# Six of eleven x tiles loaded in both layouts, six x buffers, roots on GpSimd, masks as 16-bit patterns

### What is the reference?

```python
def reference(x, positions, attn_norm_gain, w_in, q_norm_a, k_norm_a, sinks_a,
              q_norm_b, k_norm_b, w_out, mlp_norm_gain, w_up, w_down):
    cos, sin = rope_tables(positions)
    h = x
    hn = rms_norm(h, attn_norm_gain[layer])
    proj = hn @ w_in[layer]                       # 1024 -> 2304 columns
    qa, ka, va, qb, kb, vb = jnp.split(proj, SPLITS, axis=-1)
    ...
    qa = apply_partial_rope(rms_norm(qa, q_norm_a[layer]), cos, sin)   # the same for ka, qb, kb
    ...
    oa, _ = banded_attention(...)                 # window 128, sinks
    ob = dilated_attention(qb, kb, vb)            # patterns (128,1), (512,4), (2048,16)
    mix = jnp.concatenate([oa, ob], axis=-1)
    h = h + mix @ w_out[layer]
    hn = rms_norm(h, mlp_norm_gain[layer])
    h = h + jnp.square(jax.nn.relu(hn @ w_up[layer])) @ w_down[layer]
    return h
```

### What does the change do?

Tiles 5 to 10 come twice, by rows (for the squares) and by columns (for the projections), from a new input that the host lays out; ScalarE and VectorE split the columns from SBUF, and TensorE does not transpose them. The ring of x buffers has six places, one of them `v_b`, two of them `mix`. The x roots go from VectorE to GpSimd in batches cut otherwise. The angles, their sines and the table change stand first of all steps. The near and A masks arrive as bfloat16 patterns and are not cast. `rot` gets a buffer of its own.

```diff
-X_RING = 3
-X_BATCHES = ((0, 2), (2, 4), (4, 6), (6, 9), (9, TILES))
+X_BATCHES = ((0, 1), (1, 3), (3, 5), (5, 8), (8, TILES))
+TURNED = LOCAL_TILES
+X_LOADS = [("rows", j) for j in range(TURNED)] + [(k, j) for j in range(TURNED, TILES) for k in ("columns", "rows")]
+X_RING = 6
...
-    steps = [("weigh", w) for w in range(6)] + [("tables",)]
...
+    steps = [("angles",), ("rope",), ("tables",), ("weigh", 0), ("weigh", 1)]
+    steps += [("scale", 0), ("scale", 1), ("begin", 0), ("begin", 1), begin, ("warm",), ("chunk", 0, 0), ("warm",)]
+    steps += [("piece", 0), ("piece", 1), rest, ("warm",), ("squares", 0), turn_x(1)[0], ("chunk", 0, 1)]
+    steps += [turn_x(1)[1], ("x_inv", 0), ("weigh", 2)]
+    steps += [("chunk", 1, 0)] + turn_x(2) + [("read", 0), ("squares", 1), ("squares", 2), ("x_inv", 1), ("chunk", 1, 1)]
+    steps += [("chunk", 2, 0)] + turn_x(3) + [("read", 1), ("weigh", 3), ("piece", 2), ("chunk", 2, 1)]
+    steps += [("chunk", 3, 0)] + turn_x(4) + [("read", 2), ("squares", 3), ("squares", 4), ("x_inv", 2), ("chunk", 3, 1)]
+    steps += [("chunk", 4, 0), ("read", 3), ("weigh", 4), ("weigh", 5), ("piece", 3), ("chunk", 4, 1), ("read", 4)]
...
-            for k in range(4):
-                g[2 * k + 1] += turn_x(7 + k) + [("squares", 7 + k)]
+            for k, j in enumerate(range(TURNED, TILES)):
+                g[2 * k + 1].append(("x_split", j))
+                g[2 * k + 2].append(("squares", j))
             g[0].append(("piece", 4))
-            g[2] += [("piece", 5), ("rope",), ("tables",)]
+            g[2].append(("piece", 5))
             g[3].append(("constants",))
-            g[4].append(("x_inv", 3))
-            for k, at in enumerate((14, 16)):
-                g[at].append(("masks", k))
-            g[8].append(("x_inv", 4))
+            g[7].append(("x_inv", 3))
+            g[13].append(("x_inv", 4))
...
+        rot = sb("rot", [P, 2, 8 * ROPE_HALF])
...
+        x_ring = [probs[k][:, 0:D] for k in range(PROBS)] + [mix[:, t, :] for t in range(Q_TILES)]
+        x_ring.append(v_b[:, 1].rearrange("p t n -> p (t n)")[:, 0:D])
...
+            def load_x(*load):
+                n = X_LOADS.index(load)
+                if n >= X_RING:
+                    kind, j = X_LOADS[n - X_RING]
+                    if kind == "rows":
+                        sp.wait_ge(x_sumsq, j + 1)
+                    else:
+                        sp.wait_ge(x_lo_done, j - TURNED + 1)
+                    if j < TURNED:
+                        sp.wait_ge(t_done, use["turn_x", j, 1] + 1)
...
+            load_x("rows", 3)
+            load_x("rows", 4)
             load_w(3)
+            load_x("columns", 5)
+            load_x("rows", 5)
             load_w(4)
+            load_x("columns", 6)
             load_w(5)
+            load_x("rows", 6)
...
+            for j in range(7, TILES):
+                load_x("columns", j)
+                load_x("rows", j)
+            sp.dma_start(near[:], near_mask.bitcast(BF16)).then_inc(masks_landed, 16)
+            sp.dma_start(a_rows[:], a_mask.bitcast(BF16)).then_inc(masks_landed, 16)
...
+            def split_x(j):
+                x_arrived(act, "columns", j)
+                columns = x_tile("columns", j).rearrange("p (k n) -> p k n", n=P)
+                nc.scalar.activation(xT_hi[:, j, :, :], columns, ACT.Copy).then_inc(x_hi_done, 1)
...
+            def x_inverse(b):
+                cols = slice(*X_BATCHES[b])
+                var, root, tmp = x_var[:, cols], x_root[:, cols], x_tmp[:, cols]
+                pool.wait_ge(x_sumsq, X_BATCHES[b][1])
+                nc.gpsimd.tensor_scalar(var, x_ss[:, cols], 1.0 / D, EPS, ALU.mult, ALU.add).then_inc(x_var_done, 1)
+                pool.wait_ge(x_root_done, b + 1)
+                link(nc.gpsimd.tensor_tensor(tmp, root, root, ALU.mult))
+                link(nc.gpsimd.tensor_tensor(tmp, tmp, var, ALU.mult))
+                link(nc.gpsimd.tensor_scalar(tmp, tmp, -0.5, 1.5, ALU.mult, ALU.add))
+                nc.gpsimd.tensor_tensor(x_inv[:, cols], tmp, root, ALU.mult).then_inc(x_inv_done, 1)
...
+            def split_x(j):
+                dve.wait_ge(x_hi_done, j - TURNED + 1)
+                columns = x_tile("columns", j).rearrange("p (k n) -> p k n", n=P)
+                nc.vector.tensor_tensor(xT_lo[:, j, :, :], columns, xT_hi[:, j, :, :].bitcast(F32), ALU.subtract) \
+                    .then_inc(x_lo_done, 1)
...
-                if kind == "kv_a" or (kind == "kv_b" and u == 0 and t >= CHUNKS_A):
+                if kind == "kv_a":
                     freed(pe, ("turn_x", t, half))
+                elif kind == "kv_b" and u == 0 and t >= TURNED:
+                    pe.wait_ge(x_lo_done, t - TURNED + 1)
```

More of the change, by code:

```diff
@@ L231, in turn_x @@
         return [("turn_x", j, 0), ("turn_x", j, 1)]
-    steps = [("weigh", w) for w in range(6)] + [("tables",)]
[L234 to L247, removed]
+    begin, rest = turn_x(0)
+    steps = [("angles",), ("rope",), ("tables",), ("weigh", 0), ("weigh", 1)]
[6 more added lines that the diff above has]
+    steps += [("chunk", 4, 0), ("read", 3), ("weigh", 4), ("weigh", 5), ("piece", 3), ("chunk", 4, 1), ("read", 4)]
     halves = 2 * CHUNKS_U
@@ L331, in turn_uses, with split_phase @@
     return {s: n for n, s in enumerate(s for s in steps if s[0].startswith("turn_"))}
-def split_phase(nc, x, positions, attn_gain, w_in, w_out, mlp_gain, w_up, w_down, head_gains, sinks, own_mask,
+def split_phase(nc, x, x_columns, positions, attn_gain, w_in, w_out, mlp_gain, w_up, w_down, head_gains, sinks, own_mask,
                 near_mask, a_mask, ident, w_hi, w_lo, xT_hi, xT_lo, h, proj_ps, s_ps, up_ps):
@@ L377, in split_phase @@
         sq = sb("squares", [P, 8, HD])
-        last_out = slice(HEADS_A * HD + 2 * (UNITS - 1) * HD, HEADS_A * HD + 2 * UNITS * HD)
-        rot = [mix[:, t, last_out] for t in range(Q_TILES)]
+        rot = sb("rot", [P, 2, 8 * ROPE_HALF])
         cos = sb("cos", [P, TILES, ROPE_HALF])
@@ L389, in split_phase @@
         neg_sink = sb("neg_sink", [P, HEADS_A])
-        x_ss, x_var, x_ln, x_root, x_inv, x_tmp, x_tm2 = (
-            sb(f"x_{k}", [P, TILES]) for k in ("ss", "var", "ln", "root", "inv", "tmp", "tm2"))
+        x_ss, x_var, x_ln, x_root, x_inv, x_tmp = (
+            sb(f"x_{k}", [P, TILES]) for k in ("ss", "var", "ln", "root", "inv", "tmp"))
         g_ss, g_var, g_ln, g_root, g_inv, g_tmp = (sb(f"g_{k}", [P, NORMS, 8]) for k in
@@ L397, in split_phase @@
         turns = sq[:].rearrange("p h d -> p (h d)")[:, 0:TILES * ROPE_HALF].rearrange("p (t d) -> p t d", d=ROPE_HALF)
-        near_raw = v_b[:, 1].rearrange("p t n -> p (t n)")[:, 0:NEAR_W]
-        a_raw = mix[:, 1, 0:a_mask.shape[1]]
+        x_ring = [probs[k][:, 0:D] for k in range(PROBS)] + [mix[:, t, :] for t in range(Q_TILES)]
+        x_ring.append(v_b[:, 1].rearrange("p t n -> p (t n)")[:, 0:D])
         junk = pT[:].rearrange("p b n -> p (b n)")
@@ L409, in split_phase @@
         consts_ready = sem("consts_ready")
-        masks_landed, masks_ready = sem("masks_landed"), sem("masks_ready")
+        masks_landed = sem("masks_landed")
+        x_hi_done, x_lo_done = sem("x_hi_done"), sem("x_lo_done")
         w_landed = [sem(f"w_landed{b}") for b in range(STAGES_1)]
@@ L417, in split_phase @@
         x_sumsq, x_var_done, x_ln_done, x_root_done = (sem(f"x_{k}_done") for k in ("sumsq", "var", "ln", "root"))
-        x_link, x_inv_done = sem("x_link"), sem("x_inv_done")
+        x_inv_done = sem("x_inv_done")
         proj_done, raw_out, v_out = sem("proj_done"), sem("raw_out"), sem("v_out")
@@ L460, in freed, with x_tile, x_arrived @@
             eng.wait_ge(t_free[tu % 2], tu // 2 + 1)
-        def x_tile(j):
-            return probs[j % X_RING][:, 0:D]
+        def x_tile(*load):
+            return x_ring[X_LOADS.index(load) % X_RING]
+        def x_arrived(eng, *load):
+            n = X_LOADS.index(load)
+            eng.wait_ge(x_landed[n % X_RING], 16 * (n // X_RING + 1))
         def last_turn(gi):
@@ L574, in _ @@
         def _(sp):
[L575 to L580, removed]
+            def load_x(*load):
+                n = X_LOADS.index(load)
+                if n >= X_RING:
[6 more added lines that the diff above has]
+                        sp.wait_ge(t_done, use["turn_x", j, 1] + 1)
+                kind, j = load
+                sp.dma_start(x_tile(*load), x[j] if kind == "rows" else x_columns[j - TURNED]) \
+                    .then_inc(x_landed[n % X_RING], 16)
             def load_w(w):
@@ L592, in _ @@
                     sp.dma_start(stage[:, w, cols], w_in[w][:, cols]).then_inc(w_sems[w], 16)
-                sp.dma_start(x_tile(0)[:, cols], x[0][:, cols]).then_inc(x_sem, 16)
-            load_x(1)
-            load_x(2)
+                sp.dma_start(x_tile("rows", 0)[:, cols], x[0][:, cols]).then_inc(x_sem, 16)
+            load_x("rows", 1)
+            load_x("rows", 2)
             load_w(2)
-            load_x(3)
+            load_x("rows", 3)
```

(58 more changed lines are left out.)

### What did one profiled run look like?

How to read it: one execution, slowest core, us unless ns; L and a number is a source line. 1 busy time by engine, 2 the same in 40 slices (tenths; PEclk the granted TensorE clock), 3 DMA queues, 4 the chain that set the end, 5 groups by cost and what they waited for, 6 DMA issues and landing times. The chain is left out here.

```text
span 519.3 us, 9599 instructions; the slowest of 8 cores (516.1 to 519.3 us)
## 1 busy us (share of the span) xinstructions
PE 495.8 (95%) x3667; PEld 466.7 (90%) x3667; DVE 311.8 (60%) x608; ACT 250.7 (48%) x472; POOL 131.6 (25%) x260
## 2 busy tenths in 40 slices
PE   7979999989999899999998999999999999999996
PEld 7878998989999899989998798898899899899985
DVE  2587758586446773477857655465655555555553
ACT  3577744545336352356554443355454554544450
POOL 1311499580833715335404300000000000000000
PEclk9999999999999999999999999999999999999999
DMA  6565602120002110022230041176656655665622
GB/s 164 201 178 164 213 1 82 45 80 22 21 0 82 43 42 1 1 81 83 82 103 22 2 162 42 44 264 184 198 163 201 187 180 179 195 194 167 203 80 82
DMA packets 17469, 57.59 MB, mean 111 GB/s; under 512 B 2832, under 2 KB 2832, under 8 KB 17424
## 3 DMA queue, kind: packets, MB, share of 16 engines
q1 hardware_dynamic: 17424, 56.97, 34.7%
HBM read 55.92 MB, written 1.05 MB: 110 GB/s over the span
## 5 line engine op out<-in xcount | busy, mean ns | idle before, releaser
L1059 PE MATMUL proj_ps<-w_hi,xT_hi 128*128 128x256 f32 x456 | 133.2, 292 | 3.5 <-DVE v_a L891 1.9
L1061 PE MATMUL proj_ps<-w_hi,xT_lo 128*128 128x256 f32 x456 | 128.8, 283 | 0.0
L1060 PE MATMUL proj_ps<-w_lo,xT_hi 128*128 128x256 f32 x456 | 128.8, 282 | 0.0
L1278 DVE TENSOR_TENSOR w_lo<-w_stage,w_hi 128x1024 fp32r<-128x1024 f32 x60 | 73.5, 1226 | 31.5 <-ACT w_hi L1255 31.5
L1059 PEld LDWEIGHTS proj_ps<-w_hi,xT_hi 128*128 128x128 f32 x456 | 87.0, 191 | 4.9 <-issue 2.5
L1060 PEld LDWEIGHTS proj_ps<-w_lo,xT_hi 128*128 128x128 f32 x456 | 87.1, 191 | 0.2
L1061 PEld LDWEIGHTS proj_ps<-w_hi,xT_lo 128*128 128x128 f32 x456 | 87.0, 191 | 0.0
L1255 ACT ACTIVATE w_hi<-w_stage 128x1024 fp32r<-128x1024 f32 x60 | 63.2, 1054 | 30.3 <-PE s_ps L1327 28.6
L1176 PE MATMUL up_ps<-xT_hi,w_hi 128*128 128x256 f32 (+1 forms) x272 | 76.6, 282 | 0.5 <-PEq L347 0.3
L1178 PE MATMUL up_ps<-xT_hi,w_lo 128*128 128x256 f32 (+1 forms) x272 | 76.5, 281 | 0.0
L1177 PE MATMUL up_ps<-xT_lo,w_hi 128*128 128x256 f32 (+1 forms) x272 | 76.5, 281 | 0.0
(11 more groups left out here) (130 smaller groups left out, 931.2 us busy)
## 6 DMA issues: line engine op xcount, KB each, us to landing
w_stage<-w_up_in SPq DMA_DIRECT2D x32, 512.0 KB, 4.0
w_stage<-w_down_in SPq DMA_DIRECT2D x32, 512.0 KB, 4.6
w_stage<-w_in_in SPq DMA_DIRECT2D x16, 512.0 KB, 4.4
probs<-x_in SPq DMA_DIRECT2D x10, 512.0 KB, 5.2
w_stage<-w_out_in SPq DMA_DIRECT2D x8, 512.0 KB, 3.4
w_stage<-w_in_in SPq DMA_DIRECT2D x4, 256.0 KB, 7.2
own_rows<-x_in SPq DMA_DIRECT2D x2, 512.0 KB, 5.7
layer_out<-y SPq DMA_DIRECT2D x4, 256.0 KB, 2.2
```

Source lines behind the costliest of these rows:

```text
L1059: nc.tensor.matmul(out, xT_hi[:, t, k, :], hi[:, :, k, :], start=(k == 0), stop=False)
L1060: nc.tensor.matmul(out, xT_hi[:, t, k, :], lo[:, :, k, :], start=False, stop=False)
L1061: ins = nc.tensor.matmul(out, xT_lo[:, t, k, :], hi[:, :, k, :], start=False, stop=(k == KT - 1))
L1278: nc.vector.tensor_tensor(w_lo[:, slot, :], stage[:, k % STAGES_2, :], w_hi[:, slot, :].bitcast(F32), ALU.subtract).then_inc(w_lo_done, 1)
```

### What were the times without the change?

| | before |
|---|---|
| median of 3 runs | 523.04 us |
| the profiled execution | 521.1 us |
| its span on the slowest core (core 2) | 519.3 us |
| spans of all cores | 516.1 to 519.3 us |
| TensorE (PE) busy | 495.8 us, 95% |
| VectorE (DVE) busy | 311.8 us, 60% |
| ScalarE (ACT) busy | 250.7 us, 48% |
| GpSimd (POOL) busy | 131.6 us, 25% |
| DMA moved | 57.59 MB, mean 111 GB/s |

### What happened to the run time?

The edit cost 1.9% of the run time.

The kernel became slower: 530.89 us (median of 4 runs, 529.79 to 532.69) against 522.70 us for the kernel before on the same chip, a ratio of 1.0186, 95% interval 1.016 to 1.0212.

The account below looks back on a forecast made before the run. Up to about 110 us TensorE was taken as the bound; at most about 11 us of transposes and waits would go, less new waits, net about 7.5 us, giving 515.5 us, between 511.5 and 519.8.

Parts of the forecast that it names:

- two batches of roots would stand between the head norms: On GpSimd, busy from 60 to 90 us: TensorE was to wait 1 to 2 us more for the rotated heads.
- piece 3 of the weights: Rounded a chunk later, estimated to cost 1 us in front of the first q chunk.
- what TensorE no longer does: Transposes of tiles 5 to 10 vanish: 0.96 us of TensorE per tile, 5.8 us for six tiles.
- the waits that should go: TensorE's waits before about 110 us: some 2.3 us for xT_lo ahead of vanished transposes, and 1.9 us for v_a.
- new waits: 1 us for late weights, 0.5 to 1 for first chunks' reads behind roots, 1 to 2 for GpSimd's rotated heads.
- TensorE's wait of 1.9 us for v_a: Blamed on first roots of x waiting for two tiles' squares; to go with a one-tile batch and roots off VectorE.
- The angles at the start: Angles and their table move to where ScalarE and VectorE waited for DMA; given no effect.
- The DMA: Some 2.7 MB more, 9 us of transfers; if not hidden, with GpSimd's waits, about 525 us; slower given 0.05.

### Why was the prediction wrong?

The forecast was 515.5 us, 7.5 us faster; measured were 530.89 us against 522.70 us, 8.2 us slower, outside the range and on the other side.

**The main cause: the inverse roots of x wait in GpSimd's queue, and ScalarE waits for them with the rest of its queue behind it.** The forecast saw that two batches of roots would stand between the head norms and priced that at 1 to 2 us more of TensorE's wait for the rotated heads. For GpSimd's own work on the roots this was about right: its chain from the first head norm to the rotated q heads is 2.0 us longer with the roots in it (21.4 us, against 19.4 with them on VectorE). The step that failed is that nothing was counted for the others who wait: ScalarE's wait for the roots, and the reads of projections behind it. The variance of the last batch stood behind the rotation of the q heads and behind 3.75 us of weight scaling, ScalarE stood 9.72 us for it, and the reads of projections that came next in ScalarE's list had to stand behind it, though what they needed was there. TensorE has two banks for those projections; both were full, and it stood 5.21 us until one was read. An earlier batch cost it 3.30 us in the same way. With the roots back on VectorE alone these waits went to 1.3 us at most and the ratio to the kernel before fell from 1.0186 to 1.0096. With the roots left on GpSimd, but the weight scaling moved behind the last batch, TensorE's wait fell from 5.21 to 1.50 us and the ratio to 1.0117. The place in the queue is shown as the cause.

The loss can be laid out at GpSimd's steps. ScalarE's first read of a q projection of unit 1, the second unit, came 8.8 us later (107.27 us against 98.49), and behind it the two kernels are alike. GpSimd's first head norm began 1.1 us earlier; from there to the rotated q heads took 4.4 us more, 2.0 of them for the roots; from the heads to that read took 5.4 us more, which is the wait for the last batch of roots and the half clock behind it (with the roots on VectorE these 5.4 us are gone).

**The second cause: piece 3 of the weights.** It is rounded one chunk later, which the forecast priced at 1 us. On ScalarE's list it stood behind a read that needed the third batch of roots, and those need two squares that were also put late. TensorE waited 2.96 us for it at 37 us, and then ran at half clock (granted clock 0.50 from 42 to 44 us): the products of the next chunk started 0.21 us apart rather than 0.12, so some 15 of them cost 1.4 us more. Until that wait TensorE was 3.8 us ahead of the kernel before (it could have begun the first q chunk at 37.2 us, against 41.0); behind it, 0.65 us. With the two squares and the piece a chunk earlier, and nothing else changed, the ratio was 1.0125; with that and the roots on VectorE it was 1.0014 (0.9998 to 1.003). So the two together are the whole loss.

**The gain, too, was misjudged.** The forecast added what TensorE no longer does, 5.8 us for 48 transposes, to the waits that should go, some 5 us, and set 2.5 to 4 us of new waits against them. The transposes did go, but TensorE's wait of 1.9 us for v_a, which was to go because the first roots now wait for one tile only, was 4.6 us with both faults put right (the roots on VectorE, the squares and piece 3 earlier). In that kernel GpSimd began its first head norm 3.8 us earlier than before (54.27 us against 58.03). But 2.4 us of that were lost again in GpSimd's chain of norms, which took 19.4 us from its start to the rotated q heads in place of 17.0. The rest, 1.3 us at the first q read of unit 1, did not show in the times; the traced execution was also the fastest of that kernel's ten (519.68 us, median 521.53). The forecast had named GpSimd as busy 8.5 to 9.7 of 10 us from 60 to 90 us and still let TensorE's savings pass through that stretch nearly whole. In the kernel before, in the one with the roots put back on VectorE, and in the one with both faults put right, unit 1's first q read came 23.5 us after GpSimd handed over the q heads, on all eight cores of each, whatever TensorE had saved earlier.

With the first head norms put one or two gaps earlier on top of that, the heads came 1.9 us forward on the slowest core and the time did not (ratio 1.0006): there TensorE stood 3.03 us for another read of a projection, because two small steps of the last roots on VectorE took 1.82 us each beside GpSimd's weight scaling. On the one core where neither step was caught so, the read came 23.5 us after the heads again and the core ended after 513.0 us, against 516.1 to 519.3 in the kernel before. So some of the forecast gain was there to be had behind GpSimd's hand-over; that rests on one core's trace, not on a run that set it apart.

**Why GpSimd's chain grew.** The column tiles are split from SBUF, where the transposed ones were split from PSUM, so VectorE's subtraction now has both inputs in SBUF. In the trace, where such an instruction overlaps one of GpSimd's, GpSimd's is stretched. The same multiplication by the head gains took 1.02 us in the kernel before and 1.95 us after (GpSimd's timelines of before and after, then VectorE's of before and after):

```profile
60.20 1.02 POOL L784 TENSOR_TENSOR own_rows<-own_rows,head_gain_rows 128x384 f32<-128x384 f32 x1
```
```profile
59.58 1.95 POOL L811 TENSOR_TENSOR own_rows<-own_rows,head_gain_rows 128x384 f32<-128x384 f32 x1
```
```profile
60.06 1.28 DVE L877 TENSOR_TENSOR xT_lo<-t_ps,xT_hi 128x512 fp32r<-128x512 f32 x2
```
```profile
59.44 1.21 DVE L883 TENSOR_TENSOR xT_lo<-v_b,xT_hi 128x1024 fp32r<-128x1024 f32 x1
```

In the kernel before a split of 1.28 us from PSUM ran at 60.06 us beside that multiplication, which was not stretched. The Trainium skill, "SBUF — State Buffer", section "SBUF: two separate sides", states that VectorE with two SBUF inputs and a GpSimd instruction that reads SBUF exclude one another for the whole instruction. The trace agrees: 0.9 us more beside a subtraction of 1.21 us. The next two subtractions met GpSimd in the same chain, where another multiplication by the gains went from 0.74 to 1.83 us and a rotation step from 0.25 to 1.20 us. No run took this one effect away, so its 2.4 us in the chain are read from the rows, not isolated.

**What was right.** The angles at the start, put at nothing, held nothing up: the first projection began at 12.91 us, not later than before (13.65). The DMA, named as the strongest way to the other side, was not it: with 2.3 MB of the column tiles left out (five tiles' columns loaded to an eighth, so their projections are of other numbers) the ratio was 1.0199. The direction was missed by a way that the forecast had seen, but of which it priced only GpSimd's part.

### What carries over to other kernels?

A short step that other engines wait for should not be moved into the queue of an engine that holds long work at that time; what it costs is not its own duration but the work ahead of it there, plus all that stands behind the waiting instruction on the other engine. Before crediting time saved on the busiest engine, find the next hand-over that another engine makes, and see whether it comes earlier as well. When a split or a copy moves from PSUM to SBUF, look at what the neighbour on GpSimd is doing.

### What did the runs show of the hardware that I had not expected?

Tiny VectorE instructions can take as long as a GpSimd instruction beside them. In the kernel with the roots on VectorE, piece 3 earlier and the head norms earlier, two operations on 128x3 elements, which took 0.29 and 0.24 us on core 7, took 1.82 us each on the slowest core, just while GpSimd scaled two pieces of weights in 3.75 us (timelines of VectorE and of GpSimd):

```profile
71.89 1.82 DVE L883 SCALAR_TENSOR_TENSOR x_tm<-x_tmp,x_var 128x3 f32<-128x3 f32 x1
73.74 1.82 DVE L884 SCALAR_TENSOR_TENSOR x_inv<-x_tm,x_root 128x3 f32<-128x3 f32 x1
```
```profile
71.80 3.75 POOL L772 TENSOR_TENSOR w_stage<-w_stage,attn_gains 128x1024 f32<-128x1024 f32 x2
```

The first ends at 73.71 us, where the first of the two scalings should be over (half of 3.75 us behind 71.80), the second at 75.56 us, at the end of the other. On every core but core 7 at least one of the two took 1.82 us. So the roots are not safe on VectorE either, once its instructions fall beside a long one of GpSimd's.

TensorE's granted clock fell from 1.00 (2.4 GHz) to 0.50 (1.2 GHz) behind waits of 2.96, 1.88 and 5.21 us in the changed kernel, and stayed at 1.00 behind one of 3.30 us (63 to 66 us). With both faults put right the same wait of 1.88 us for split weights left it at 1.00 (46 to 54 us). The length of the last wait alone did not tell which it would be.
